# The identity in a load of its own ahead of everything, products of zeros before two groups of transposes, and squares placed behind the turned copies

### Which function is being tuned?

```python
def rms_norm(x, gain):
    xf = x.astype(jnp.float32)
    y = xf * lax.rsqrt(jnp.mean(xf * xf, axis=-1, keepdims=True) + NORM_EPS) * gain.astype(jnp.float32)
    return y.astype(x.dtype)
...
    for l in range(DEPTH):
        h = rms_norm(x, mix_pre_gain[l])
        (a_q, a_k, a_v, b_cq, b_ckv, b_kr,
         c_q, c_k, c_v, d_q, d_k, d_v) = split_columns(h @ w_in[l])
...
    y = jnp.concatenate([y_sb, y_ml, y_sg], axis=2).reshape(b, s_len, MIX_WIDTH_2)
    return jnp.matmul(y.astype(xn.dtype), w_out)
```

### Which lines change?

At the start, the 128 columns of the identity are loaded by themselves ahead of X, and the other 512 columns of CON behind the first 8 weight pieces; TensorE waits for the identity before the transposes, and for the rest of CON behind them. TensorE runs 9 products of zeros first. The squares of the first norm of a layer of block 1 come after the high parts on ScalarE, in both layers; at the start, two high and low parts instead of four come ahead of the first weight parts. In block 2, 12 products of zeros (128x512 bf16 into bank 0) stand ahead of the turn of token tile 0, in both layers. Each load of the attention sinks now counts on another load's semaphore; the three waits that follow from it are cut below.

```diff
@@ -186,10 +186,10 @@
         def stage(**programs):
             return namedtuple("Stage", programs)(**programs)
 
-        def keep_busy(count):
+        def keep_busy(count, b=7):
 
             for _ in range(count):
-                nc.tensor.matmul(bank[7][:, :], ZERO[:, 0:P], ZERO[:, :], start=True, stop=True)
+                nc.tensor.matmul(bank[b][:, :], ZERO[:, 0:P], ZERO[:, :], start=True, stop=True)
 
         def post_norm(turn, done, out_bank, gain, gain_sem, mg, junk):
 
@@ -675,7 +675,7 @@
                 sp.dma_start(w_uq, a["mla_w_uq"][l].rearrange("(k p) n -> p k n", p=P)).then_inc(S(f"lat_params_{l}"), 16)
                 sp.dma_start(w_ukv, a["mla_w_ukv"][l, :, :]).then_inc(S(f"lat_params_{l}"), 16)
                 sp.dma_start(ax_gain, a["ax_gain"][l:l + 1, :].broadcast_to([P, 384])).then_inc(S(f"ax_gain_{l}"), 16)
-                sp.dma_start(sink, a["sw_sink"][l:l + 1, :].broadcast_to([P, 4])).then_inc(S(f"sink_loaded_{l}"), 16)
+                sp.dma_start(sink, a["sw_sink"][l:l + 1, :].broadcast_to([P, 4])).then_inc(S(f"ax_gain_{l}"), 16)
                 sp.dma_start(arena(bias_at, 4 * NT * T), a["rpb_rows"][l, :, :]).then_inc(S(f"rpb_loaded_{l}"), 16)
 
             def mixing(l):
...
@@ -1196,8 +1196,8 @@
                     up_down.act(act, following.highs if l + 1 < L else nothing)
                     after_ffn.act(act)
                     if l + 1 < L:
+                        pre.act_high(act)
                         pre.act_squares(act)
-                        pre.act_high(act)
 
                 def dve(dve):
                     up_down.dve_early(dve)
@@ -1230,11 +1230,12 @@
             with nc.Block() as b:
                 @b.sync
                 def _(sp):
+                    sp.dma_start(CON[:, 0:P], a["consts"][:, 0:P]).then_inc(S("ident_loaded"), 16)
                     for t in range(NT):
                         sp.dma_start(X[:, t, :], a["x"][0, t * P:(t + 1) * P, :]).then_inc(S(f"x_loaded{t}"), 16)
-                    sp.dma_start(CON[:, :], a["consts"][:, :]).then_inc(S("consts_loaded"), 16)
                     sp.dma_start(GAINS[:, :, :, :], a["norm_gains"]).then_inc(S("gains_loaded"), 16)
                     first.load(sp, 0, PIECES)
+                    sp.dma_start(CON[:, P:], a["consts"][:, P:]).then_inc(S("consts_loaded"), 16)
                     sp.dma_start(ARENA[:, EXTRA_AT:EXTRA_AT + NCONST1], a["consts1"][:, :]
                                  ).then_inc(S("consts1_loaded"), 16)
                     load_params(sp, 0)
@@ -1254,23 +1255,23 @@
 
                 @b.scalar
                 def _(act):
+                    act.wait_ge(S("gains_loaded"), 16)
+                    pre.act_high(act, 0, 2)
+                    first.highs(act, 0, 2)
+                    pre.act_high(act, 2, KD)
+                    first.highs(act, 2, UNITS)
                     pre.act_squares(act)
-                    act.wait_ge(S("gains_loaded"), 16)
-                    pre.act_high(act, 0, 4)
-                    first.highs(act, 0, 2)
-                    pre.act_high(act, 4, KD)
-                    first.highs(act, 2, UNITS)
                     for l in range(L):
                         mixings[l].act(act)
                         feedings[l].act(act)
 
                 @b.vector
                 def _(dve):
-                    nc.vector.memset(ZERO[:, :], 0.0)
+                    nc.vector.memset(ZERO[:, :], 0.0).then_inc(S("zeros_set"), 1)
                     dve.wait_ge(S("gains_loaded"), 16)
-                    pre.dve_low(dve, 0, 4)
+                    pre.dve_low(dve, 0, 2)
                     first.lows(dve, 0, 2)
-                    pre.dve_low(dve, 4, KD)
+                    pre.dve_low(dve, 2, KD)
                     first.lows(dve, 2, UNITS)
                     for l in range(L):
                         mixings[l].dve(dve)
@@ -1278,8 +1279,11 @@
 
                 @b.tensor
                 def _(pe):
+                    pe.wait_ge(S("zeros_set"), 1)
+                    keep_busy(9)
+                    pe.wait_ge(S("ident_loaded"), 16)
+                    pre.pe(pe)
                     pe.wait_ge(S("consts_loaded"), 16)
-                    pre.pe(pe)
                     for l in range(L):
                         mixings[l].pe(pe)
                         feedings[l].pe(pe)
@@ -2210,6 +2214,8 @@
                     ml_values(1)
                     ml_rows(pe, 2)
                     ml_rows(pe, 3)
+                    pe.wait_ge(S("ml_probs"), 2)
+                    keep_busy(12, 0)
                     turn_y(0)
                     out(0, 0)
                     out(0, 1)
```

More of the change, by code:

```diff
@@ L858, in act @@
                             high_parts(G_MLA + 2 * k, G_MLA + 2 * k + 2)
-                    act.wait_ge(s_("sink_loaded"), 16)
+                    act.wait_ge(s_("ax_gain"), 32)
                     high_parts(G_AX, G_NA)
@@ L920, in axial_scaled @@
                         dve.wait_ge(s_("ax_rstd"), 1)
-                        dve.wait_ge(s_("ax_gain"), 16)
+                        dve.wait_ge(s_("ax_gain"), 32)
                         dve.wait_ge(s_("taken"), 3)
@@ L998, in dve @@
                             rope_axial(32, "col").then_inc(s_("axial_ready"), 1)
-                    dve.wait_ge(s_("sink_loaded"), 16)
+                    dve.wait_ge(s_("ax_gain"), 32)
                     nc.vector.tensor_scalar(nsink, sink, -1.0, None, ALU.mult)
```

### What does the profiler show before the change?

How to read it: one execution, slowest core, us unless ns; L and a number is a source line. 1 busy time by engine, 2 the same in 40 slices (tenths; PEclk the granted TensorE clock), 3 DMA queues, 4 the chain that set the end, 5 groups by cost and what they waited for, 6 DMA issues and landing times. The chain is left out here.

```text
span 2265.6 us, 29363 instructions
## 1 busy us (share of the span) xinstructions
PE 2024.5 (89%) x8898; PEld 1309.2 (58%) x8904; DVE 1717.5 (76%) x4195; ACT 849.5 (37%) x2088; POOL 707.6 (31%) x653
## 2 busy tenths in 40 slices
PE   8999999999999999889887778799988898787776
PEld 6779997779989764445433233297644454333332
DVE  6767786767767689778788787676887787878875
ACT  6656666666657732111211111177321112111110
POOL 1300002200001035354554445010354445544450
PEclk9999999999999999999989999999999999999999
DMA  6255433354526669999999999966699999999997
GB/s 231 93 200 193 175 114 127 122 188 177 184 93 189 226 256 421 420 421 421 421 421 422 422 422 422 374 192 217 271 421 420 421 421 421 421 421 422 422 421 317
DMA packets 138649, 700.35 MB, mean 309 GB/s; under 512 B 14392, under 2 KB 40248, under 8 KB 66872
## 3 DMA queue, kind: packets, MB, share of 16 engines
q0 software_dynamic: 73728, 536.90, 57.2%
q1 hardware_dynamic: 64824, 162.22, 20.8%
HBM read 698.03 MB, written 1.05 MB: 309 GB/s over the span
## 5 line engine op out<-in xcount | busy, mean ns | idle before, releaser
L2201 PE MATMUL bank<-ARENA 128*128 128x512 f32 x2048 | 984.5, 623 | 190.4 <-PEq L2199 187.2
L2580 DVE CUSTOM_DVE_ANT_0 ARENA<-ARENA 128x1024 f32<-128x1024 f32 x512 | 626.3, 1224 | 213.4 <-DMA ARENA<-in_uv_rows,ARENA 202.3
L2201 PEld LDWEIGHTS bank<-ARENA 128*128 128x128 f32 x2048 | 381.0, 198 | 702.0 <-issue 701.1
L2034 POOL DMA_INDIRECT ARENA<-in_uv_rows,ARENA x512 | 589.9, 1152 | 570.9 <-POOLq L2049 343.3
L157 PE MATMUL bank<-PARTS,PARTS 128*128 128x256 f32 (+6 forms) x1488 | 467.6, 314 | 0.0
L158 PE MATMUL bank<-PARTS,PARTS 128*128 128x256 f32 (+6 forms) x1488 | 467.2, 314 | 0.0
L156 PE MATMUL bank<-PARTS,PARTS 128*128 128x256 f32 (+3 forms) x1424 | 456.8, 321 | 8.2 <-DVE PARTS L285 3.9
L2338 ACT ACTIVATE ARENA<-ARENA 128x1 f32<-128x1 f32 x416 | 82.9, 202 | 873.9 <-DVE ARENA L2580 869.6
L157 PEld LDWEIGHTS bank<-PARTS,PARTS 128*128 128x128 f32 (+2 forms) x1488 | 283.0, 190 | 13.4 <-issue 1.0
L158 PEld LDWEIGHTS bank<-PARTS,PARTS 128*128 128x128 f32 (+2 forms) x1488 | 282.6, 190 | 13.8
L156 PEld LDWEIGHTS bank<-PARTS,PARTS 128*128 128x128 f32 x1424 | 271.0, 190 | 27.1 <-issue 6.5
(11 more groups left out here) (283 smaller groups left out, 2044.0 us busy)
## 6 DMA issues: line engine op xcount, KB each, us to landing
ARENA<-in_w_up_tiles SPq DMA_DIRECT2D x44, 1024.0 KB, 6.7
ARENA<-in_w_down SPq DMA_DIRECT2D x44, 512.0 KB, 3.8
ARENA<-in_w_out SPq DMA_DIRECT2D x32, 512.0 KB, 4.7
ARENA<-in_wq_tiles SPq DMA_DIRECT2D x16, 1024.0 KB, 12.0
ARENA<-in_w_in SPq DMA_DIRECT2D x40, 384.0 KB, 4.0
ARENA<-in_w_in SPq DMA_DIRECT2D x24, 512.0 KB, 8.9
ARENA<-in_w_in SPq DMA_DIRECT2D x40, 256.0 KB, 3.2
ARENA<-in_uv_rows,ARENA POOLq DMA_INDIRECT x512, 31.1
```

The lines of the kernel that those rows point to most:

```text
L2034: nc.gpsimd.indirect_dma_start(out=slot[slot_of[i]], out_offset=None, in_=table[:, :], in_offset=bass.IndirectOffsetOnAxis(ap=number, axis ...
L2201: last = mm(row_banks[t][n][:, :], diag[i], slot[slot_of[i]][:, D + n * 512:D + (n + 1) * 512], start=(c == 0), stop=(c == NPICK - 1), ski ...
L2580: v.tensor_tensor_reduce(u, u, xn[:, t, :], 1.0, 0.0, ALU.mult, ALU.add, to).then_inc(S("dots_ready"), 1)
```

### How fast was the old version?

| what | value |
|---|---|
| median of 3 runs | 2271.69 us (2271.43 to 2271.98) |
| span of the profiled execution (its own time was not recorded) | 2265.6 us |
| TensorE busy, weight loads apart | 2024.5 us (89%) |
| VectorE busy | 1717.5 us (76%) |
| ScalarE busy | 849.5 us (37%) |
| GpSimd busy | 707.6 us (31%) |
| DMA moved | 700.35 MB, mean 309 GB/s |
| mean granted TensorE clock of the span | 0.976 |

### What was predicted before the run?

TensorE was taken to bound the kernel wherever the change touches it: +6.6 us at the start, -0.7 in block 1's second layer, -1.7 in block 2, net +4.2, less a little absorbed by later waits: 2275.6 us, within 0.2%.

### Faster or slower?

Change in run time: +0.16%.

The changed kernel takes 2273.23 us (median of 17 runs, 2270.79 to 2276.91), the kernel before, run beside it, 2269.55 us (17 runs, 2267.13 to 2271.98). The ratio is 1.0016, with a 95% interval of 1.0009 to 1.0023: 3.7 us slower, between 2.0 and 5.2. The profiled execution took 2273.91 us, its span is 2272.1 us and its mean granted clock 0.976, the same as before.

A forecast was written before the change was run, and what follows sets the result against it.

The forecast's parts named there:

- the main cause: Start: TensorE waits for the rest of CON, queued behind 8 weight pieces; the first product starts 5.0 us later.
- The landing of the other constants: Start: the rest of CON, queued behind 8 weight pieces, lands near 16.9 us.
- The low clock after the idle time: Start: after some 9 us idle, TensorE restarts at half rate for about 4 us, 2 us lost.
- The sum at the start: Start: later first product and low clock, less 0.4 us absorbed between early products, together +6.6 us.
- The operands of the first product: Start: turned copies and first parts could be ready near 8.5 us, over 3 us sooner.
- The squares behind the copies in block 1's second layer: Block 1, second layer: copies at 343.87 us no longer stand behind a square, -0.7 us.
- The zeros in block 2: Block 2's output products: zeros prevent the clock's fall, -2.5 and -1.0 us; with overrun, together -1.7.
- The step that failed outright: Block 2: 12 zeros (2.6 us) overrun a wait of 1.7 us, +0.9 us in each layer.
- The aside: Start: were the rest of CON to land early, the start would gain 3 us, the time be 2266 us.
- the strongest way to the other side: Start and block 2: cold restart costs 3 us more and zeros give nothing back, 2279 us.

### Why was the prediction right, and which terms it mis-sized?

The prediction was 2275.6 us, within 0.2%: 3.9 us above the kernel before. Measured were 2273.2 us, 3.7 above it. Most of the difference between the two times, 2.1 of 2.4 us, is the kernel before itself, which took 2271.7 us in the 3 runs known then and 2269.6 in 17. The direction and the main cause held. Several terms had the wrong size or should not have been there, and their errors cancel in part, so that the sum came out so close is in part luck.

The main cause: the change lets TensorE turn X 3 us sooner, but then makes it wait for constants that are queued behind eight weight pieces. The first product starts at 17.9 us instead of 11.95, with 10.6 us of idle time that end with that landing. With this one wait moved behind block 1, and every load left in its place, the first product starts at 10.7 us and the kernel takes 2265.8 us instead of 2273.2: that wait, and the low clock that follows it, cost 7.4 us, more than the whole loss.

- The landing of the other constants, which the first product has to wait for, was put near 16.9 us. It came at 17.9, so this term was mis-sized by 1.0: up to 10 us the queue moved 2.59 MB in the changed kernel and 2.88 MB before (sum of the GB/s of 2 us stretches), which at 387 GB/s is 0.8 us. The five profiles with the identity loaded first lie between 2.57 and 2.67 MB, the two with the old start at 2.86 and 2.88; what slows the queue there is not shown. The Trainium skill, page "DMA: Bandwidth & Descriptors", section "Queues, rings and completion order", says that on each DMA engine descriptors are consumed in ring order. The trace agrees: 64 KB at the head landed after 1.9 us, 256 KB behind the weights after 10.3.
- The low clock after the idle time was put at 2 us. The first 12 products came 0.35 us apart instead of 0.19, which is 1.9 us, and the granted clock reads 0.50 there; with 14 products of zeros run during that wait, the way from the first product to the second chunk of the input projection took 1.9 us less. In another profile with the same start it was 1.5. Right.
- The sum at the start was +6.6, with 0.4 us absorbed by idle time between early products. It was +8.0 by the first turn of the rotated heads, 52 us into the kernel: the landing came 1.0 later, and nothing was absorbed.
- The operands of the first product (the turned copies and the first weight part) were to be ready near 8.5 us, over 3 us sooner. They were ready near 10. ScalarE's table load of 1.28 us ran at 0.75 us before, while X was still loading, and runs at 6.65 us in the changed kernel, ahead of the first copy: with the squares moved away, the first work of ScalarE is a copy that has to wait for TensorE. The prediction left this load out. It costs nothing as long as the other constants land at 17.9 us, and by these rows it takes 1.28 us of what an earlier landing would give; no run took it away.
- The squares behind the copies in block 1's second layer were put at -0.7. From the turn of X's second token tile to the first turn of the rotated heads it is 34.97 us before, and 34.2 to 34.3 in all six profiles with the later squares. Right.
- The zeros in block 2 were to give back 2.5 and 1.0 us of low clock. In the traces the 32 output products fall from 16.92 and 15.42 us to 13.97 each, so 2.95 and 1.45. But of four groups without the zeros (two profiles of two layers) one ran in 13.97 us as well. Their mean lies 1.8 us above 13.97, which is a better, though rough, estimate of the gain per layer. With the zeros taken out the kernel took 2.6 us longer, 1.3 per layer.
- The step that failed outright: the zeros were to overrun their wait and cost 0.9 us per layer. They cost nothing. The distance from an earlier point of the stage, its gating products, to the first output product is 17.26 us with zeros and 17.24 without (17.27 in the kernel before), because the turned tile waits for ScalarE, which finishes its exponentials first in either case. I had read TensorE's wait alone, and not what its result waits for next.
- The aside that with the constants landing early the start would gain 3 us and the kernel take 2266 us hit the time (2265.8) for a wrong reason. That was luck. With the wait moved behind block 1 the first product gains 1.3 us and not 3 (1.28 of the missing 1.7 is the table load, as an estimate from its length), the second chunk 0.5, and 44 us into the kernel nothing is left; with the old start put back, and the rest of the change kept, the time is the same (2266.2). The 4 us come from the second layer's copies and the output products.
- The outcome named as the strongest way to the other side, 2279 us, does not add up: 3 us more at the restart alone make 2278.6, and zeros that give nothing back add 1.7 to 3.5.

Net, by the traces: the start cost 1.4 us more than predicted, and block 2 gave back 2.7 us more in the pair of traces, or about 1.9 with the mean of 1.8 per layer. Added up with that mean, 8.0 - 0.7 - 3.6 is 3.7 us, which is what was measured. That it meets the measured time exactly is chance: the 8.0 is from one pair of traces, and in a second profile of the old start the first products ran at half clock and the rotated heads came 1.9 us later. By whole times, with the old start put back, the changed start costs 7.1 to 7.5 us and the rest of the change gives back 3.4 to 3.8, depending on which timing of the kernel before (2269.6 or 2270.0) is taken.

### What carries over to other kernels?

When a load is split to let its first part come early, look up which wait now guards the second part and where that part stands in the queue: a wait that was free while the load was first can cost the length of everything put ahead of it, and the low clock after the idle time on top. Put the wait where the data is first read. Before charging a filler with its overrun, look at what the next engine does at that time: a consumer that is busy anyway makes the filler free.

### What did the runs show of the hardware?

- The same code at the same time ran at either clock. The first product of the unchanged start came at 11.95 and 11.87 us in two profiles, and the products followed at 0.19 us in one and 0.35 us in the other; block 2's output products without zeros took 13.97 us once and 15.42 to 16.92 us three times. The Trainium skill, page "TensorE: Matmul & The Clock Gate", section "Part 1: The HAM clock gate (the "warmup" mystery)", says of the number of slow products at a start that "it's run-variable". The traces agree (12 slow products in one profile of the changed start, 10 in another), and block 2 shows it in the middle of a kernel as well.
- At the start of a span the clock column is not to be trusted: it reads 1.00 from 12 to 16 us in the profile with products 0.35 us apart. The nine products of zeros at the start of the changed kernel took 4.02 us under 1.00 as well, where twelve of the same took 2.75 us in block 2. There the distance of the products tells the clock.
